# A fused two-block layer: moving SiLU, sums of squares, softmax scaling and weight subtraction around the memory projection

### What does this kernel compute?

```python
proj = rmsnorm(h, norm_mix_g) @ w_in
fq, fk, fv, ff, gq, gf, gi, gg = jnp.split(proj, split_idx, axis=-1)
fox_out = fox_attention(heads(fq), heads(fk), heads(fv), log_sigmoid(ff + bias))   # blocks of 128 queries, softmax
rec = hgrn2_chunkwise(gq, gf, gi, lbs)
rec = rmsnorm(rec, hgrn_norm_g) * silu(gg)
h = h + jnp.concatenate([fox_out, rec], -1) @ w_out
mem_n = rmsnorm(mem, norm_mem_g)
kv = mem_n @ w_xkv
h = h + memory_cross_attention(rmsnorm(h, norm_x_g), mem_n, w_xq, w_xkv, w_xo)
# then a ReLU-squared feed-forward, and the second block (convolution, state-space mixer, feed-forward)
```

### What was edited?

The work is the same; its order on ScalarE and VectorE changes. On ScalarE the four SiLUs of the gate `gg` move from ahead of the 12 memory steps into step 1, and the copy of head 3's sums of squares moves to the head of the memory norm in step 0. On VectorE, in head 3: the sums of squares of memory tiles 0 to 3 at level 6 become tiles 0 to 2 at level 6 and 3 to 5 at level 7; the last gather, the subtraction of the first memory strip and the product for `hZ[2]` come ahead of the softmax scaling of query block 2; and `mem_low` of tiles 6 and 7 moves behind the softmax scaling of query block 3.

```diff
--- before.py
+++ after.py
@@ -1142,10 +1142,6 @@
                         for n in range(4 * s - 32, 4 * s - 28):
                             mem_high(n)
                     fox_refill(t, s)
-            act.wait_ge(sem("gg_raw"), HG)
-            for t in range(HG):
-                act_(tile(hgg, t), tile(hgg, t), ACT.Silu).then_inc(sem("gg_s"), 1)
-            out_sums(HG - 1)
 
             def mem_turned(t):
                 ps = wait_full(act, ("mv", t))
@@ -1161,6 +1157,7 @@
                 if s % 3 == 0:
                     fox_first(HG - 1, s)
                 if s == 0:
+                    out_sums(HG - 1)
                     root(NORM["mem"], dst=memrstd, w=NMEM)
                     act.drain()
                     act_(s_hn, s_hn, ACT.Sqrt, bias=eps_ap(EPS), scale=1.0 / P)
@@ -1169,6 +1166,10 @@
                 if s == 1:
                     fox_refill(HG, 1)
                 fox_stored(HG - 1, s)
+                if s == 1:
+                    act.wait_ge(sem("gg_raw"), HG)
+                    for t in range(HG):
+                        act_(tile(hgg, t), tile(hgg, t), ACT.Silu).then_inc(sem("gg_s"), 1)
                 for m in MEM_DONE[s - 2] if s > 1 else []:
                     if m >= KT:
                         mem_turned(m - KT)
@@ -1784,16 +1785,16 @@
                     fox_strips(t, l)
                     if t == 0 and l in (4, 6):
                         fox_gates(l // 2 - 2)
-                    if t == HG - 1 and l == 6:
-                        for n in range(4):
+                    if t == HG - 1 and l > 5:
+                        for n in range(3 * l - 18, 3 * l - 15):
                             mem_sum(n)
 
                 dve.wait_ge(sem("h_eb"), 2 * t + 1)
                 TTop(hZ[:, 0, :], tile(hkk, t), hE[:, 0, :], ALU.mult)
                 dve.drain().then_inc(sem("h_qk"), 1)
+                gather(t, LEVELS - 1)
                 if t == HG - 1:
-                    fox_normalise(t - 1, 2)
-                gather(t, LEVELS - 1)
+                    sub_direct(AT["mem"])
 
                 dve.wait_ge(sem("h_eb"), 2 * t + 2)
                 TTop(hZ[:, 2, :], tile(hqq, t), hE[:, 1, :], ALU.mult)
@@ -1801,12 +1802,11 @@
                 dve.drain()
                 if t == 0:
                     fox_gates(2)
-                if 0 < t < HG - 1:
+                if t:
                     fox_normalise(t - 1, 2)
                 fox_strips(t, 8)
                 fox_strips(t, 9)
                 if t == HG - 1:
-                    sub_direct(AT["mem"])
                     for n in range(2):
                         mem_low(n)
                 ps = wait_full(dve, ("hs", t))
@@ -1821,14 +1821,16 @@
                 if t:
                     fox_logits(t - 1, TT - 1)
                 if t == HG - 1:
-                    for n in range(2, KT):
+                    for n in range(2, 6):
                         mem_low(n)
                 fox_strips(t, 10)
                 if t:
                     fox_normalise(t - 1, TT - 1)
                 fox_strips(t, 11)
+            for n in range(6, KT):
+                mem_low(n)
             sub_direct(AT["mem"] + 2)
-            for n in range(4, KT):
+            for n in range(6, KT):
                 mem_sum(n)
             dve.drain().then_inc(ssum_rdy, 1)
```

### What did one profiled run look like?

The page is one execution under the profiler, slowest core; times in us unless marked ns, Lnnn a source line. Parts: engine busy times, 40 slices in busy tenths (PEclk is TensorE's granted clock), DMA queues, the critical chain, the costliest instruction groups (busy, mean ns, idle before and its releaser), DMA issues.

```text
span 1963.0 us, 26271 instructions
## 1 busy us (share of the span) xinstructions
PE 1895.4 (97%) x9362; PEld 1561.3 (80%) x9362; DVE 1013.5 (52%) x1639; ACT 1086.0 (55%) x1511; POOL 258.1 (13%) x302
## 2 busy tenths in 40 slices
PE   7989989999999999999999999999999989999996
PEld 6777778877888888878878888888788868888885
DVE  5276665435514132358888877688632263133134
ACT  7445576543533333454578897688564554344342
POOL 0100001110111111111111111111111111111110
PEclk9999999999999999999999999999999999999998
DMA  7744457862988989859777768866879849888884
GB/s 231 171 109 110 116 140 192 201 133 65 207 193 191 196 192 193 193 134 215 178 165 185 179 163 209 205 174 165 223 171 197 188 106 210 194 192 194 192 177 108
DMA packets 94345, 341.56 MB, mean 174 GB/s; under 512 B 10488, under 2 KB 10488, under 8 KB 93984
## 3 DMA queue, kind: packets, MB, share of 16 engines
q0 software_dynamic: 42912, 155.21, 43.8%
q1 hardware_dynamic: 46800, 169.14, 29.2%
q10 hardware_dynamic: 4528, 15.81, 2.3%
HBM read 335.85 MB, written 4.28 MB: 173 GB/s over the span
## 4 chain that ended last, share of the span: by engine, by line
PE 79%; DVE 12%; ACT 3%; DVEq 2%; issue 2%; DMA 2%; ACTq 1%; SPq 0%
PE bank L383 21%; PE bank L384 20%; PE bank L385 20%; DVE ssum L2010 5%; PE bank L492 2%; PE bank L494 2%; PE bank L493 2%; DMA wl<-in_weights 1%; PE work L461 1%; DVE xt L2044 1%; PE bank L398 1%; PE bank L400 1%; PE bank L399 1%; PE work L512 1%; PE work L760 1%
## 5 line engine op out<-in xcount | busy, mean ns | idle before, releaser
L934 ACT ACTIVATE wh<-raw 128x1024 fp32r<-128x1024 f32 x298 | 315.3, 1058 | 608.0 <-PE bank L385 537.7
L383 PE MATMUL bank<-XAh,wh 128*128 128x512 f32 x1400 | 552.9, 395 | 13.2 <-DVE XAl L1544 9.3
L385 PE MATMUL bank<-XAh,wl 128*128 128x512 f32 x1400 | 546.5, 390 | 0.0
L384 PE MATMUL bank<-XAl,wh 128*128 128x512 f32 x1400 | 546.4, 390 | 0.0
L914 POOL DMA_DIRECT2D wl<-in_weights x298 | 257.9, 865 | 1673.4 <-ACT wl L935 1637.0
L383 PEld LDWEIGHTS bank<-XAh,wh 128*128 128x128 f32 x1400 | 263.8, 188 | 71.5 <-issue 15.3
L935 ACT ACTIVATE wl<-raw 128x1024 fp32r<-128x1024 f32 x298 | 310.8, 1043 | 0.0
L385 PEld LDWEIGHTS bank<-XAh,wl 128*128 128x128 f32 x1400 | 263.7, 188 | 55.8
L384 PEld LDWEIGHTS bank<-XAl,wh 128*128 128x128 f32 x1400 | 263.9, 188 | 53.9 <-issue 0.7
L383 PE MATMUL bank<-XBh,wh 128*128 128x512 f32 x720 | 282.0, 392 | 0.4 <-DVE wl L1491 0.4
L384 PE MATMUL bank<-XBl,wh 128*128 128x512 f32 x720 | 280.9, 390 | 0.0
(11 more groups left out here) (340 smaller groups left out, 2092.1 us busy)
## 6 DMA issues: line engine op xcount, KB each, us to landing
raw<-in_weights SPq DMA_DIRECT2D x294, 512.0 KB, 5.9
wl<-in_weights POOLq DMA_DIRECT2D x290, 512.0 KB, 7.9
arena<-scratch ACTq DMA_DIRECT2D x20, 512.0 KB, 5.5
wraw<-in_weights SPq DMA_DIRECT2D x12, 512.0 KB, 7.7
raw<-in_weights SPq DMA_DIRECT2D x8, 384.0 KB, 4.0
wl<-in_weights POOLq DMA_DIRECT2D x8, 384.0 KB, 6.1
h<-in_xT SPq DMA_DIRECT2D x4, 512.0 KB, 7.6
spill<-cst ACTq DMA_DIRECT2D x8, 256.0 KB, 6.6
```

The lines of the kernel that those rows point to most:

```text
L383: mm(bank[s][:, 0:w], hi, tile(X[0], k, w), start=(n == 0), stop=False)
L384: mm(bank[s][:, 0:w], hi, tile(X[1], k, w), start=False, stop=False)
L385: last = mm(bank[s][:, 0:w], lo, tile(X[0], k, w), start=False, stop=(n == len(kts) - 1))
L934: act_(wh[j % 4][:, :], raw[a % 2][:, :], ACT.Copy)
```

### How fast was the old version?

| | before |
|---|---|
| median of 3 runs | 1964.76 us (1962.98 to 1965.04) |
| profiled execution: time, span | 1964.76 us, 1963.0 us |
| TensorE matmul busy | 1895.4 us (97%) |
| VectorE busy | 1013.5 us (52%) |
| ScalarE busy | 1086.0 us (55%) |
| GpSimd busy | 258.1 us (13%) |
| TensorE share of the chain that ended last | 79% |

### Did it help?

Slower: a run takes 0.54% more time than it did.

| | before | changed |
|---|---|---|
| median | 1964.94 us (1962.98 to 1965.57, 5 runs) | 1976.58 us (1972.75 to 1976.96, 5 runs) |
| ratio to before | | 1.0054, 95% interval 1.0042 to 1.0067 |
| profiled execution: time, span | 1964.76 us, 1963.0 us | 1971.88 us, 1970.1 us |

The account below looks back on a forecast made before the run. TensorE, busy 97% of the span, was taken as the bound. Delays of 3.3 + 3.5 = 6.8 us, less 1.7 for a vanished wait, gave 1964.8 + 4.9 = 1969.7 us, between 1966.3 and 1972.5.

Parts of the forecast that it names:

- VectorE scales the softmax weights of query block 2 later: End of head 3: TensorE stands about 3.7 us before block 2's turn, the 1.39 us wait disappears; about 2.3 us net.
- The low part of memory tile 6 comes later: Memory projection: mem_low of tiles 6 and 7 follows block 3's softmax; 2 us more, one given back: 3.3 us late.
- SiLU ahead of the rounding of memory strip 4 (mem+4): Memory projection: SiLU, 3.48 us, precedes the rounding of strip mem+4, which comes 6.8 us later; the 1.72 us wait vanishes.
- The sum: Memory projection: strip mem+4 comes 6.8 us later, less 1.7 for the vanished wait before mem+5: about 4.9 us.
- The time moves only where TensorE is made to stand: Whole span: TensorE is busy 97%, so only where it stands does time move; 1964.8 + 4.9 = 1969.7 us.
- The strongest way to not slower: End of head 3 onward: delays overlap waits (1.39, 0.42, 1.72 us), under 2 us left, 1966.5 us; same 0.34, faster 0.07.

### Why was the prediction right about the waits and wrong about the time?

The main cause of the 11.6 us: in the 45 us around the end of head 3 and the start of the memory projection, TensorE waits 10.1 us instead of 5.1, and it then works at a lower clock, so that the same work in this stretch lasts another 3 to 4 us. The forecast had the first part and left out the second. Another 2.5 to 3.6 us of the 11.6 lie outside what the stretch shows; see below.

- *VectorE scales the softmax weights of query block 2 later, about 2.3 us net.* Right. TensorE waits 3.36 us before it transposes this block, and the 1.39 us wait for ScalarE's copies behind it is gone: 2.0 us.
- *The low part of memory tile 6 comes later because it follows another softmax: 2 us, of which one is given back at the memory norm.* The two together cost 1.3 us, near the 1 us forecast, by two misses that nearly cancel. The wait for tile 6 is 1.49 us, and little came back: the wait before the norm went from 0.97 to 0.81 us, with ScalarE's copy of head 3's sums of squares now its releaser. The forecast put the move of this copy at nothing. VectorE's sums for the norm were ready at 273.1 us, the copy ran only at 275.41; with VectorE's part of the change alone, and the copy in its old place, TensorE doesn't wait there.
- *SiLU ahead of the rounding of memory strip 4 (mem+4) delays that strip, and the wait before the next strip vanishes.* Right. The wait before mem+4 went from 0.42 to 3.84 us and the 1.72 us wait is gone. With ScalarE's part of the change alone that wait is 3.83 us, and the kernel takes 1968.09 us against 1965.28.
- *The sum: 6.8 less 1.7 us, 4.9 us of longer waits.* The subtraction gives 5.1; the trace has 4.99 in the stretch. The sum of the waits was right.
- *The time moves only where TensorE is made to stand, so 1964.8 + 4.9.* Here it failed. This step took TensorE's work to last as long as before. The stretch without its waits lasts 31.6 us before and 34.6 us in the changed kernel (35.7 in a second trace of it), because the granted clock falls to windows of 0.69 and 0.66 (0.50 and 0.73) behind the two long waits. Strip mem+4, forecast to start 6.8 us late, started 8.5 us late, counted from the start of the stretch: the waits up to it had grown by 6.7 us, and the other 1.8 us were slower work. When TensorE was given added matmuls of constants in its three longer waits for VectorE (before the transposing of block 2, before tile 6 and before mem+4), the clock stayed at 1.00, the rest of the stretch was 31.3 us, and the kernel took 1970.56 us instead of 1976.07 on the same chip. That is 5.7 us above before: nearly what was forecast, with the clock held up.
- *The strongest way to not slower: the delays overlap with waits that were there.* Two of them did vanish (1.39 and 1.72 us), as the sum already had it; more didn't.

Slower work also hides waiting: with the three waits filled TensorE comes sooner to what it waits for, and waits, added matmuls included, 11.16 us in the stretch instead of 10.11. So holding the clock up shortened the stretch by 2.2 to 3.3 us (42.45 against 44.68 and 45.79), less than the 3 to 4 us by which the work is slower.

The clock's two levels are in the records: 0.50, which is 1.2 GHz, in the window 260 to 265 us of the changed kernel's second trace, and 1.00, which is 2.4 GHz, before the wait. The Trainium skill, "TensorE: Matmul & The Clock Gate", section "HAM oscillation — how this bites in real kernels", describes this for a kernel that waits for transfers: in the wait the clock gate throttles TensorE, and the work behind it starts slow. The traces agree, here with a wait for VectorE of 3.37 us ahead of that window.

Where the remainder lies is settled only in part. The medians differ by 5.5 us between the changed kernel and the one with the waits filled, the stretches of the two traces by 45.79 - 42.45 = 3.3 us. Lower-clock windows also come up elsewhere, in differing places from one execution to the next: in the second trace of the changed kernel at 125 to 130 and 1430 to 1435 us, in the first at neither, and in that of before at 125 to 130 (0.66) and 1420 to 1425 us (0.81). For all 5 us windows outside 245 to 300 us, 5 us times what the clock lacks to 1.00 adds up to 23.5 us before, 23.4 in the first and 27.2 in the second trace of the changed kernel, and 22.9 with the waits filled. So the second trace has more lower clock outside the stretch as well, and the first has not: its span is 7.1 us longer than that of before and its stretch 8.0, against 10.1 and 9.1 in the second. Executions of the changed kernel range from 1971.88 to 1979.41 us. Whether the change makes those more frequent, one or two traces per kernel can't tell. The two parts of the change alone cost 7.0 (VectorE's) and 2.8 us (ScalarE's), together 9.8 of the 11.6.

### What carries over to other kernels?

On a kernel where TensorE is busy 97% of the time, price a new wait of TensorE as the wait plus what its clock may lose behind it: here 5.0 us of longer waits came with 3 to 4 us of slower work right behind them. Before reordering a side engine, walk through each in-order list and ask which instruction TensorE will next stand on; work moved out of a gap that cost nothing lands in front of something that is awaited. Here that work is SiLU: it left a place where ScalarE now stands idle for 5.46 us, waiting for TensorE. Added matmuls of constants inside a wait are a quick test for the clock's share.

### What did the runs show of the hardware that was not expected?

- The clock doesn't fall only behind one long wait. With the scaling of block 2 put back, no wait before 268 us was over 1.13 us, yet the windows from 265 to 275 had 0.82 and 0.84; before the change, single waits of 1.39 and 1.72 us left it at 1.00.
- Nor does it fall behind every long wait. A wait of 3.76 us at about 90 us, ahead of everything that the change touches, left all windows from 90 to 100 us at 1.00 in the trace of before; behind the same wait (3.77 us) the changed kernel's first trace has 0.74 and 0.58. So what a wait costs in clock differs from one execution to the next.
- At the lower clock the time from one memory tile's three matmuls to the next's went from 0.36 to 0.64 us, and the group of transposes at 259.28 in the second trace took 1.54 us, against 0.82 for the same group before.
- Matmuls of two constants held the clock here: 50 of them took 2.96 us in the wait before the transposing of block 2 and 56 took 3.30 in the wait before mem+4, and the windows behind them stayed at 1.00.
